# A float32 two-block kernel: table comparisons ahead of the weight split, another spread of gathers, early loads and a re-divided exit norm in the first expert stage

## The chip, the cores and the metric

The kernel runs on one core of a Trainium2 chip. The metric is the device time of one execution in microseconds. Times are the kernel before's own: 3791.73 us is the median of three runs (3785.59 to 3792.56).

## The reference, cut to what matters

Two blocks run one after the other on 256 latent tokens of width 1024, in float32. The first has two layers: an mLSTM and window-attention mixer and then a gated linear attention mixer, each followed by a layer norm and a product-key expert layer (PEER). In the first layer the 256 context tokens pass through it as well. The change is in the first layer's expert part and in the norm behind it:

```python
def block(hb):                                   # _peer: 128 tokens, 8 heads
    q = (hb @ wq).reshape(tc, PEER_HEADS, 2, PEER_HALF)
    s = jnp.einsum('thpk,hpnk->thpn', q, keys)   # 128 keys in each half
    s_top, i_top = lax.top_k(s, PEER_TOPK)       # 16 of 128
    cand = s_top[:, :, 0, :, None] + s_top[:, :, 1, None, :]
    best, pos = lax.top_k(cand.reshape(tc, PEER_HEADS, -1), PEER_TOPK)
    ...
    act = jax.nn.gelu(jnp.einsum('td,thed->the', hb, u[eid]), approximate=False)
    return jnp.einsum('the,thed->td', g * act, v[eid])
...
x = _layernorm(DEEPNORM_ALPHA * x + g2 * f_lat, ln_w[layer, 1], ln_b[layer, 1])
hl = x * (1.0 + sc1) + sh1                       # the next layer's modulation
```

## The kernel before, in words

The first layer's expert stage (`first_experts`) handles four tiles of 128 tokens. Three (the dense ones, DW = 384 tokens) are computed against all 128 x 128 experts. The fourth (SPARSE = 3) gathers its 128 chosen expert rows for each token instead.

The **up phase** has 128 rounds of one expert row of 128 experts. In round r TensorE does 24 products (`products_u`: 8 chunks by 3 passes, since a float32 weight is split in a high and a low part). ScalarE rounds the raw weights three rounds ahead (`split_high(r + 3)`, tile expert_high), VectorE subtracts to get the rest (`split_low(r + 3)`, tile expert_ring_low). ScalarE also takes the gelu of each result.

Beside this VectorE runs the top-16 **selection** of the four tiles, and behind it the **gathered** tile's work (`sparse`): 128 multiply-reduces on gathered u rows and 128 multiply-adds on gathered v rows. Both are generators whose steps bear a nominal price in ns; each round adds a budget (EARLY_NS, TABLE_NS, and DOWN_NS in the down phase) and steps are taken until it is used up. GpSimd issues the gathers as slots come free (3 for u, 4 for v).

From round 32 on each up round also makes a **table group** of four tokens' pair weights, 96 groups in all. VectorE compares indices (`equal`), ScalarE scales one half (`shares`, tile hot_weighted, four instructions), TensorE multiplies the two (`table_of`, 4 products), ScalarE moves the result out (`table_out`), and SyncE stores a block of four groups in HBM. In both kernels a group's `equal` and `shares` are done in the round before its products: `equal(r + 1 - 32)` stands in VectorE's round r.

The **down phase** has 128 rounds of 18 products of 512 columns (`products_v`). VectorE multiplies gelu and pair weight (`weigh`), which are loaded back from HBM (`load_ge`: four rounds at a time; `load_w`: eight rounds). KEPT = 4 gelu rows never leave SBUF. The **exit stage** (`gla_front`) then applies gate and layer norm, turns the rows, and makes the next mixer's queries and keys.

Every engine works its own instructions off in order, and waits for the others through semaphores. ScalarE's round r before is: gelu(r), split_high(r + 3), shares of the next round's group, table_out of the last round's.

## Time and profile before

| | |
|---|---|
| median of three runs | 3791.73 us |
| the profiled execution | 3789.86 us, its span 3787.8 us |
| busy | TensorE 94%, its weight loads 83%, VectorE 72%, ScalarE 45%, GpSimd 10% |
| up phase | 488.2 to 1209.0 us |
| down phase | 1232.3 to 1791.2 us |
| exit stage's end | 1857.4 us |

The stage of the change takes 1369 us of the span. Times in the trace are microseconds from the span's start. TensorE counts as busy while a matmul's modelled window is open, and neighbouring windows overlap, so that short waits do not show in its busy share.

### The profile page before, as it was taken

What the parts mean: (1) busy time and instruction counts of PE and PEld (TensorE: products, weight loads), DVE (VectorE), ACT (ScalarE), POOL (GpSimd) and SP (SyncE); (2) the same over time, 40 slices, a digit from 0 to 9 for tenths busy, and PEclk for the clock granted to TensorE, in tenths of its full rate; (3) what the DMA queues carried; (4) which work ended last, traced back from release to release, by engine and by line L of the source; (5) the groups of instructions that cost most, each with busy time, mean ns of one, the idle gap of its engine ahead of it and who ended that gap; (6) DMA issues with size and microseconds to landing.
All of it is one profiled execution on the core that took longest, in us unless ns stands there. A gap on an engine that the chain in (4) does not pass through costs nothing. (4 is left out here: it accounts for less than half of the span.)

```text
span 3787.8 us, 56067 instructions
## 1 busy us (share of the span) xinstructions
PE 3556.8 (94%) x21807; PEld 3153.1 (83%) x21807; DVE 2732.2 (72%) x5456; ACT 1689.3 (45%) x3029; POOL 395.3 (10%) x282
## 2 busy tenths in 40 slices
PE   7999999999997999998699999999997899989899
PEld 5777998999897877887577999998886888988798
DVE  4557366878786888888546797778887767766775
ACT  4344233555554333333434444443334535564554
POOL 0000000000454343343200000000000000000000
PEclk9999999999999999999899999999998999999999
DMA  5133366544899999998213575556665213442243
GB/s 229 63 132 133 114 244 253 186 168 167 324 352 346 332 390 365 369 381 310 85 51 145 184 231 186 167 184 229 251 242 187 112 72 146 181 169 90 83 173 139
DMA packets 181767, 773.02 MB, mean 204 GB/s; under 512 B 22976, under 2 KB 70592, under 8 KB 131584
## 3 DMA queue, kind: packets, MB, share of 16 engines
q1 hardware_dynamic: 144640, 635.20, 46.3%
q0 software_dynamic: 36864, 134.23, 9.4%
q8 instruction: 175, 2.87, 0.3%
q14 instruction: 88, 0.72, 0.1%
HBM read 699.38 MB, written 69.99 MB: 203 GB/s over the span
## 5 line engine op out<-in xcount | busy, mean ns | idle before, releaser
L2907 DVE TENSOR_TENSOR expert_ring_low<-expert_ring,expert_high 128x1024 fp32r<-128x1024 f32 x256 | 312.9, 1222 | 169.9 <-ACT expert_high L3236 166.6
L2192 ACT ACTIVATE expert_high<-expert_ring 128x1024 fp32r<-128x1024 f32 x256 | 270.6, 1057 | 211.3 <-PE ps L2119 211.3
L1922 DVE TENSOR_TENSOR expert_ring_low<-expert_ring,expert_high 128x1024 fp32r<-128x1024 f32 x256 | 311.7, 1219 | 70.7 <-ACT expert_high L2192 70.7
L3133 PE MATMUL ps<-hidden_high,expert_high 128*128 128x384 f32 x1024 | 353.7, 345 | 0.0
L3135 PE MATMUL ps<-hidden_high,expert_ring_low 128*128 128x384 f32 x1024 | 344.2, 336 | 0.0
L3134 PE MATMUL ps<-hidden_low,expert_high 128*128 128x384 f32 x1024 | 343.8, 336 | 0.0
L3236 ACT ACTIVATE expert_high<-expert_ring 128x1024 fp32r<-128x1024 f32 x256 | 270.0, 1055 | 118.0 <-PE ps L3170 112.5
L3424 POOL DMA_INDIRECT x<-in_peer_rows,spots x128 | 181.4, 1417 | 1107.7 <-DVE spots L2979 605.0
L2088 PE MATMUL ps<-peer_hT_high_peer,expert_high 128*128 128x256 f32 x1024 | 293.9, 287 | 0.6 <-DVE expert_ring_low L1922 0.5
L2090 PE MATMUL ps<-peer_hT_high_peer,expert_ring_low 128*128 128x256 f32 x1024 | 287.0, 280 | 0.0
L2089 PE MATMUL ps<-peer_hT_low,expert_high 128*128 128x256 f32 x1024 | 287.0, 280 | 0.0
L3170 PE MATMUL ps<-expert_high,weighted_high 128*128 128x512 f32 x768 | 242.4, 397 | 43.0 <-DVE weighted_low L3064 42.8
L3170 PE MATMUL ps<-expert_ring_low,weighted_high 128*128 128x512 f32 x768 | 240.0, 394 | 0.0
L3170 PE MATMUL ps<-expert_high,weighted_low 128*128 128x512 f32 x768 | 239.4, 393 | 0.0
L3250 ACT ACTIVATE hot_weighted<-equal,pair_table 128x128 f32<-128x128 f32 x384 | 122.8, 390 | 240.7 <-DVE equal L3040 240.7
L3170 PEld LDWEIGHTS ps<-expert_high,weighted_high 128*128 128x128 f32 x768 | 145.7, 191 | 77.1 <-DVE weighted_low L3064 23.9
L3430 POOL DMA_INDIRECT chosen_v<-in_peer_v,spots x128 | 182.2, 1423 | 210.1 <-DVE x L3030 195.8
L5520 PE MATMUL ps<-hT_high,units_high 128*128 128x256 f32 x704 | 200.1, 284 | 0.0
L5520 PE MATMUL ps<-hT_low,units_high 128*128 128x256 f32 x704 | 199.5, 283 | 0.0
L5520 PE MATMUL ps<-hT_high,weight_ring_low 128*128 128x256 f32 x704 | 199.4, 283 | 0.0
L2088 PEld LDWEIGHTS ps<-peer_hT_high_peer,expert_high 128*128 128x128 f32 x1024 | 194.3, 190 | 1.2 <-DVE expert_ring_low L1922 1.2
L2089 PEld LDWEIGHTS ps<-peer_hT_low,expert_high 128*128 128x128 f32 x1024 | 194.6, 190 | 0.0
(777 smaller groups left out, 9762.4 us busy)
## 6 DMA issues: line engine op xcount, KB each, us to landing
expert_ring<-in_peer_u SPq DMA_DIRECT2D x128, 1024.0 KB
expert_ring<-in_peer_v SPq DMA_DIRECT2D x128, 1024.0 KB
weight_ring<-in_ffn_w_up SPq DMA_DIRECT2D x22, 2048.0 KB, 7.5
weight_ring<-in_w_in SPq DMA_DIRECT2D x14, 2048.0 KB, 7.3
weight_ring<-in_w_mod SPq DMA_DIRECT2D x12, 2048.0 KB, 7.5
mod_slot<-in_w_mod SPq DMA_DIRECT2D x12, 2048.0 KB, 10.5
pair_weights<-pair_weights_out SPq DMA_DIRECT2D x24, 1024.0 KB
gelu_first<-gelu_out SPq DMA_DIRECT2D x62, 384.0 KB
```

Of the source, the lines that this page charges most:

```text
L1922: dve.tensor_tensor(piece(low, n), piece(raw, n), high[:, n % LEAD, :].bitcast(F32), ALU.subtract).then_inc(low_done, 1)
L2088: pe.matmul(o, b[:, s], hT_h[:, c, :], start=(c == 0), stop=False)
L2089: pe.matmul(o, b[:, s], hT_l[:, c, :], start=False, stop=False)
L2090: mm = pe.matmul(o, lo[:, s], hT_h[:, c, :], start=False, stop=(c == DC - 1))
L2192: act.activation(high[:, n % LEAD, :], piece(raw, n), ACT.Identity).then_inc(high_done, 1)
L2907: dve.tensor_tensor(self.piece(G.e_low, n), self.piece(G.e_raw, n), G.e_high[:, n % LEAD, :].bitcast(F32), ALU.subtract).then_inc(self.S.l ...
L3133: pe.matmul(o, b[:, s], B.hs[0][:, c, 0:DW], start=(c == 0), stop=False)
L3134: pe.matmul(o, b[:, s], B.hs[1][:, c, 0:DW], start=False, stop=False)
L3135: mm = pe.matmul(o, lo[:, s], B.hs[0][:, c, 0:DW], start=False, stop=(c == DC - 1))
L3170: mm = pe.matmul(G.ps[:, 2 * t + h, :], (B.ah, B.al)[x][:, r % 3, t * P:(t + 1) * P], v[y][:, h * 512:(h + 1) * 512], start=(r == 0 and (x ...
L3236: act.activation(G.e_high[:, n % LEAD, :], self.piece(G.e_raw, n), ACT.Identity).then_inc(S.high_done, 1)
L5520: mm = pe.matmul(G.ps[:, k % 8, 0:SEQ], w[x][:, c, q * P:(q + 1) * P], self.hT[y][:, c, :], start=(c == 0 and (x, y) == PASSES[0]), stop=( ...
```

## The change

- EARLY_NS goes from 2600 to 3900, TABLE_NS from 2300 to 3300 while selection lasts, and 2200 is the up rounds' budget for gathered work after it (PICKS_NS), with none from round 120 on. DOWN_NS goes from 1700 to 1450. Counted through the code, the selection's last step moves from round 82 to round 54. By the end of the up phase 47 u rows and 37 v rows of the gathered tile had been used before; now it is about 63 and 53.
- VectorE does `equal` ahead of `split_low`, and ScalarE does `shares` ahead of `gelu` and `split_high`.
- Twelve even rounds from 60 to 82 make two table groups, so the last group falls in round 115 and not in round 127.
- Loads of gelu and pair weights for the down phase are issued behind round 125 of the up phase, not behind its end. 20 gelu rows stay in SBUF (STAY), not 4. The first down round takes tiles 1 and 2 first, and waits for the last gelu only ahead of tile 0.
- x and the key weights are loaded during the last down rounds. The query weights are split in down rounds 120 to 123 by ScalarE and VectorE, not in the exit stage by ScalarE and GpSimd.
- In the exit stage VectorE makes scale and shift, ScalarE applies them (`normed`). The norm's w and b are folded into the modulation (`hidden_scales`), and the kept x gets them off the turned path (`keep`). Key weights are split by VectorE, not GpSimd.

```diff
-EARLY_NS, TABLE_NS, DOWN_NS = 2600, 2300, 1700
+EARLY_NS, TABLE_NS, PICKS_NS, DOWN_NS = 3900, 3300, 2200, 1450
+PAUSE_FROM = 120
+STAY, RING = 20, 4
+DOUBLED = range(60, 84, 2)
+TABLE_ROUND = [r for r in range(TABLES_AT, N_KEYS) for _ in range(2 if r in DOUBLED else 1)][0:TABLES]
...
+    def up_budget(self, r):
+        if "selected" not in self.at:
+            return EARLY_NS if r < TABLES_AT - 1 else TABLE_NS
+        return PICKS_NS if r < PAUSE_FROM else 0
...
             at["now"] = r
+            for g in self.tables_in(r + 1):
+                self.equal(dve, g)
             if r < N_KEYS - 1:
                 self.split_low(dve, r + LEAD)
-            if 0 <= r + 1 - TABLES_AT < TABLES:
-                self.equal(dve, r + 1 - TABLES_AT)
-            left += EARLY_NS if r < TABLES_AT - 1 else TABLE_NS
+            left += self.up_budget(r)
...
         for r in range(N_KEYS):
+            if r == N_KEYS - 1:
+                self.high_weights(act, 0)
+                self.high_weights(act, 1)
+            for g in self.tables_in(r + 1):
+                self.shares(act, g)
             self.gelu(act, r)
             if r in (0, 2):
                 keep_rows(r // 2)
             self.split_high(act, r + LEAD)
-            if 0 <= r + 1 - TABLES_AT < TABLES:
-                self.shares(act, r + 1 - TABLES_AT)
...
-            if r > TABLES_AT:
-                self.table_out(act, r - TABLES_AT - 1)
+            for g in self.tables_in(r - 1):
+                self.table_out(act, g)
...
-        pe.wait_ge(S.gelu_done, N_KEYS)
+        pe.wait_ge(S.gelu_done, N_KEYS - 1)
...
+            if p == UNITS_U - 2:
+                assert stored == BLOCKS
+                sp.wait_ge(S.table_ready, DT)
+                for b in range(2):
+                    sp.wait_ge(self.ge_stored[b], 16 * (N_KEYS - STAY) // (2 * UJ))
+                self.load_ge(sp, 0)
+                self.load_ge(sp, 1)
+                for b in range(2):
+                    sp.wait_ge(self.w_stored[b], 16 * BLOCKS // 2)
+                self.load_w(sp, 0)
+                self.load_w(sp, 1)
...
             if r == N_KEYS - E_SLOTS:
+                sp.wait_ge(S.aw_done, self.weights_end(W_LOADS - 2))
+                sp.dma_start(B.x_last[:, :], G.x_spill[:, SPARSE, :]).then_inc(S.x_landed, 16)
+                sp.wait_ge(S.dotted, PAIRS)
+                sp.dma_start(G.x[:, 0:SPARSE, :], G.x_spill[:, 0:SPARSE, :]).then_inc(S.x_landed, 16)
                 G.ws.refill(sp, S.pv_done, (N_KEYS - E_SLOTS,))
+            if r == N_KEYS - UJ:
+                sp.wait_ge(S.aw_done, N_KEYS)
+                sp.dma_start(G.front.k.raw[:, :, :], G.front.k.src).then_inc(S.k_landed, 16)
         G.ws.refill(sp, S.pv_done, (N_KEYS, N_KEYS, N_KEYS))
-        sp.wait_ge(S.dotted, PAIRS)
-        sp.dma_start(G.x[:, 0:SPARSE, :], G.x_spill[:, 0:SPARSE, :]).then_inc(S.x_landed, 16)
...
             def second(t):
-                z, s = F.z[:, t % 2, :], F.st[:, t, :]
+                s = F.st[:, t, :]
                 dve.wait_ge(std_ready, t + 1)
                 step(dve.reciprocal(s[:, 15:16], s[:, 14:15]))
-                step(dve.scalar_tensor_tensor(z, z, s[:, 12:13], F.rows_w[:, :], ALU.subtract, ALU.mult))
                 step.wait()
-                dve.scalar_tensor_tensor(G.x[:, t, :], z, s[:, 15:16], F.rows_b[:, :], ALU.mult, ALU.add).then_inc(x_normed, 1)
+                dve.scalar_tensor_tensor(s[:, 14:15], s[:, 12:13], -1.0, s[:, 15:16], ALU.mult, ALU.mult).then_inc(scales_ready, 1)
...
+            def normed(t):
+                act.wait_ge(scales_ready, t + 1)
+                act.activation(zs[t], zs[t], ACT.Identity, scale=F.st[:, t, 15:16], bias=F.st[:, t, 14:15]).then_inc(z_normed, 1)
```

First VectorE, in two neighbouring table rounds with gathered work, of the kernel before: the subtraction of a weight's high part, the comparison, then steps of the gathered tile.

```order
L2907 TENSOR_TENSOR expert_ring_low<-expert_ring,expert_high 128x1024
L3040 TENSOR_TENSOR equal_4885<-iota,pair_table_4910 128x1024
L3009 SCALAR_TENSOR_TENSOR x,dots_4914<-x,hidden_rows_4887 128x1024
L2907 TENSOR_TENSOR expert_ring_low<-expert_ring,expert_high 128x1024
L3040 TENSOR_TENSOR equal_4885<-iota,pair_table_4910 128x1024
L3030 SCALAR_TENSOR_TENSOR x<-chosen_v_4882,coefs_4916,x 128x1024
L3009 SCALAR_TENSOR_TENSOR x,dots_4914<-x,hidden_rows_4887 128x1024
```

The same engine and work in the changed kernel, two rounds again:

```order
L3053 TENSOR_TENSOR equal_4885<-iota,pair_table_4911 128x1024
L2920 TENSOR_TENSOR expert_ring_low<-expert_ring,expert_high 128x1024
L3043 SCALAR_TENSOR_TENSOR x<-chosen_v_4882,coefs_4917,x 128x1024
L3022 SCALAR_TENSOR_TENSOR x,dots_4915<-x,hidden_rows_4887 128x1024
L3053 TENSOR_TENSOR equal_4885<-iota,pair_table_4911 128x1024
L2920 TENSOR_TENSOR expert_ring_low<-expert_ring,expert_high 128x1024
```

The comparison has moved from behind the subtraction to ahead of it, so that it now stands directly behind the gathered steps of the round before.

ScalarE in two neighbouring table rounds of the kernel before (gelu, rounding of a weight, the four scaled comparisons, the table's way out):

```order
L3243 ACTIVATE gelu_out_4911<-ps 128x384
L3236 ACTIVATE expert_high<-expert_ring 128x1024
L3250 ACTIVATE hot_weighted_4886<-equal_4885,pair_table_4910 128x128 x4
L3259 ACTIVATE pair_weights_out_4884<-ps 128x128x4
L3243 ACTIVATE gelu_out_4911<-ps 128x384
```

And in the changed kernel:

```order
L3292 ACTIVATE hot_weighted_4886<-equal_4885,pair_table_4911 128x128 x4
L3285 ACTIVATE gelu_out_4912<-ps 128x384
L3278 ACTIVATE expert_high<-expert_ring 128x1024
L3301 ACTIVATE pair_weights_out_4884<-ps 128x128x4
L3292 ACTIVATE hot_weighted_4886<-equal_4885,pair_table_4911 128x128 x4
```

The four scaled comparisons have moved ahead of the gelu and of the rounding in their round.

SyncE around its last store of pair weights, before:

```order
L3333 DMA expert_ring<-in_peer_v 128x2048
L3409 DMA pair_weights<-pair_weights_out_4884 128x2048
L3333 DMA expert_ring<-in_peer_v 128x2048
L3409 DMA pair_weights<-pair_weights_out_4884 128x2048
L3339 DMA gelu_in_4883<-gelu_first 128x1536 x2
L3347 DMA pair_weights_in_4906<-pair_weights 128x24x64
L3347 DMA pair_weights_in_4906<-pair_weights 128x24x128
```

And now:

```order
L3382 DMA expert_ring<-in_peer_u 128x2048 x2
L3464 DMA pair_weights<-pair_weights_out_4884 128x2048
L3382 DMA expert_ring<-in_peer_u 128x2048
L3382 DMA expert_ring<-in_peer_v 128x2048 x3
L3388 DMA gelu_in_4883<-gelu_first 128x1536 x2
L3396 DMA pair_weights_in_4906<-pair_weights 128x24x64
L3396 DMA pair_weights_in_4906<-pair_weights 128x24x128
L3382 DMA expert_ring<-in_peer_v 128x2048 x3
```

The first down loads of gelu and pair weights now follow a load of expert rows some rounds behind the last store, where they followed the last store at once.

## Rows read from the trace of the kernel before

**Rows 1.** Busy time by stretch (start:end length, busy by engine, PEclk, DMA share, GB/s).
```profile
488.20:663.05 174.85, 174.85 (x1106) 154.73 (x1105) 116.98 (x437) 59.43 (x84) 0.00 (x0) 1.00 0.70 257
663.05:802.11 139.06, 131.94 (x769) 125.19 (x768) 115.75 (x281) 79.04 (x172) 3.57 (x3) 0.99 0.49 176
802.11:1143.36 341.25, 328.17 (x1928) 312.73 (x1927) 265.42 (x439) 188.68 (x427) 99.01 (x64) 0.99 0.73 268
1143.36:1209.00 65.64, 64.12 (x377) 60.45 (x375) 53.74 (x58) 35.95 (x84) 32.91 (x22) 1.00 0.96 346
1232.30:1791.20 558.90, 539.19 (x2336) 442.46 (x2336) 479.19 (x644) 198.13 (x267) 223.97 (x165) 0.98 0.97 358
```

**Rows 2.** Waits in the up rounds ahead of the tables (total, times, longest).
```profile
ACT gelu_out L3243 <- PE ps L3135: 104.2, 31, 4.7
```

**Rows 3.** The gelu's own rows in the table rounds, and its waits.
```profile
L3243 ACT ACTIVATE gelu_out<-ps x71: 469/472/491, 806.2 to 1203.3; 128x384 f32<-128x384 f32 x71
...
  PE ps L3135: 0.2, 1
```

**Rows 4.** Timeline of VectorE over one table round (start, length, instruction, idle before).
```profile
1199.28 1.23 DVE L2907 TENSOR_TENSOR expert_ring_low<-expert_ring,expert_high 128x1024 fp32r<-128x1024 f32 x1 [1.96 <-ACT expert_high L3236]
1200.42 1.22 DVE L3040 TENSOR_TENSOR equal<-iota,pair_table 128x1024 f32<-128x1024 f32 x1
1201.56 1.22 DVE L3009 SCALAR_TENSOR_TENSOR x<-x,hidden_rows 128x1024 f32<-128x1024 f32 x1
...
1202.70 1.28 DVE L3030 SCALAR_TENSOR_TENSOR x<-chosen_v,coefs,x 128x1024 f32<-128x1024 f32 x1
1204.79 1.23 DVE L2907 TENSOR_TENSOR expert_ring_low<-expert_ring,expert_high 128x1024 fp32r<-128x1024 f32 x1 [0.81 <-ACT expert_high L3236]
```

**Rows 5.** Timeline of ScalarE over the same round.
```profile
1201.67 1.28 ACT L3250 ACTIVATE hot_weighted<-equal,pair_table 128x128 f32<-128x128 f32 x4 [2.43 <-DVE equal L3040]
1202.86 0.57 ACT L3259 ACTIVATE pair_weights_out<-ps 128x512 f32<-128x512 f32 x1
1203.34 0.47 ACT L3243 ACTIVATE gelu_out<-ps 128x384 f32<-128x384 f32 x1
1203.71 1.05 ACT L3236 ACTIVATE expert_high<-expert_ring 128x1024 fp32r<-128x1024 f32 x1
```

**Rows 6.** Timeline of TensorE, a table round after a stall.
```profile
924.61 1.05 PE L3158 MATMUL ps<-hot_weighted,equal 128*128 128x128 f32 x8
925.42 0.42 PE L3133 MATMUL ps<-hidden_high,expert_high 128*128 128x384 f32 x1
...
929.68 1.27 PE L3158 MATMUL ps<-hot_weighted,equal 128*128 128x128 f32 x8
```

**Rows 7.** Busy time over ten table rounds with selection work.
```profile
835.16:890.28 55.12, 54.57 (x322) 51.67 (x321) 47.53 (x169) 30.84 (x70) 0.00 (x0) 1.00 0.51 188
```

**Rows 8.** SyncE's issue of the first two pair-weight loads.
```profile
1220.91 7.00 SPq L3347 DMA_DIRECT2D pair_weights_in<-pair_weights  x2
```

**Rows 9.** VectorE at the change of phase.
```profile
1230.37 0.56 DVE L3058 TENSOR_TENSOR weighted<-gelu_out,pair_weights_in 128x384 f32<-128x384 f32 x1 [18.50 <-DMA pair_weights_in<-pair_weights]
```

**Rows 10.** Waits in the down phase.
```profile
DVE weighted L3058 <- DMA gelu_in<-gelu_first: 58.3, 18, 7.4
...
PE ps L3170 <- DVE weighted_low L3064: 19.5, 9, 5.2
```

**Rows 11.** The exit: SyncE's load of x.
```profile
1792.10 0.42 SPq L3401 DMA_DIRECT2D x<-x_spill  x1
```

**Rows 12.** The exit: VectorE's first instruction.
```profile
1807.86 2.35 DVE L3945 TENSOR_TENSOR norm_z<-ps,gate_row 128x1024 f32<-128x1024 f32 x2 [21.47 <-PEq L120]
```

**Rows 13.** The exit: TensorE's first transposes.
```profile
1824.90 3.45 PE L3903 MATMUL ps<-ident,x 128*128 128x128 f32 x16 [33.74 <-DVE x L3966]
```

**Rows 14.** TensorE's clock behind an idle of 2.08 us and one of 1.89 us.
```profile
1571.90:1575.30 3.40, 3.40 (x8) 2.72 (x9) 3.37 (x5) 1.47 (x2) 1.02 (x2) 0.51 0.99 402
1641.00:1644.40 3.40, 3.40 (x15) 2.80 (x16) 3.37 (x5) 1.48 (x2) 1.01 (x2) 1.00 0.97 404
```

More of the change, by code:

```diff
@@ L2886, in mod_unit, with tables_in @@
         return next((u for u in range(self.mod.hi) if 3 + 5 * u // 2 == r), None)
+    def tables_in(self, r):
+        return [g for g in range(TABLES) if TABLE_ROUND[g] == r]
     def weights_of(self, r):
@@ L3108, in run @@
         dve.wait_ge(S.summed, PAIRS)
+        dve.wait_ge(S.shifts_set, 2)
+        dve.wait_ge(S.q_low, QUARTERS)
 class ExpertsTensor(Experts):
@@ L3166, in products_v @@
         v = (G.e_high[:, n % LEAD, :], self.piece(G.e_low, n))
-        for t in range(DT):
+        for t in (1, 2, 0):
+            if r == 0 and t == 0:
+                pe.wait_ge(S.gelu_done, N_KEYS)
             for x, y in PASSES:
@@ L3914, in rows @@
                 mm.then_inc(k_ready, 1)
-            pe.wait_ge(x_normed, PT)
-            for q in range(QUARTERS):
-                turn(0, q)
+            for t in range(PT):
+                pe.wait_ge(z_normed, t + 1)
+                for q in range(QUARTERS):
+                    if t == 0 and q == 2:
+                        pe.wait_ge(y_used, 1)
+                    turn(0, t, q)
             pe.wait_ge(y_used, PT + 1)
             for q in range(QUARTERS):
-                pe.wait_ge(q_low, q + 1)
                 pe.wait_ge(h_low, q + 1)
@@ L3974, in _ @@
             gated(0)
+            first(0)
             gated(1)
-            first(0)
+            dve.wait_ge(y_used, 2)
+            second(0)
             first(1)
-            second(0)
+            gated(2)
             second(1)
-            dve.wait_ge(x_normed, 2)
-            gated(2)
-            gated(3)
             for q in range(QUARTERS):
                 hidden_low(0, q)
+            for q in range(QUARTERS):
+                dve.wait_ge(k_high, q + 1)
+                dve.tensor_tensor(F.k.low[:, 2 * q:2 * q + 2, :], F.k.raw[:, 2 * q:2 * q + 2, :],
+                                  F.k.high[:, 2 * q:2 * q + 2, :].bitcast(F32), ALU.subtract).then_inc(k_low, 1)
             first(2)
+            gated(3)
+            second(2)
             first(3)
-            second(2)
             second(3)
+            keep(0)
+            keep(1)
             dve.wait_ge(gate_high, 1)
@@ L3992, in _ @@
                 hidden_low(1, q)
+            step.wait()
         @block.scalar
@@ L4030, in _ @@
             std(2)
+            normed(2)
+            for h in range(2):
+                query_out(h)
             std(3)
-            for h in range(H_C):
+            normed(3)
+            for h in range(2, H_C):
                 query_out(h)
```

165 lines of the change are left out of this document (91 added, 74 removed).

## The prediction

> **What bounds the kernel now.** I read the timeline by rounds first, then the waits, then the timelines of two engines against each other. By busy time TensorE is the bound of the up phase: in the 341.25 us from VectorE's round 55 to its round 115 it is busy for 328.17 [rows 1]. The waits say otherwise. Ahead of the tables ScalarE's gelu waits for TensorE 31 times, 104.2 us in all [rows 2]; there TensorE does set the pace. From 802 to 1207 us the same gelu runs 71 times and waits for TensorE once, for 0.2 us [rows 3]. Nobody in the table rounds waits for TensorE. When shares are ready early, a table round takes it 5.07 us, from one group of table products (924.61) to the next (929.68) [rows 6]; yet the usual round takes 5.51.
>
> Those 5.51 us are a loop between VectorE and ScalarE [rows 4, 5]. I follow it from start to start: subtraction at 1199.28 to comparison at 1200.42, 1.14; to the first share at 1201.67, 1.25; four shares to the table's way out at 1202.86, 1.19; to the gelu at 1203.34, 0.48; to the rounding at 1203.71, 0.37; to the next subtraction at 1204.79, 1.08. Sum 5.51. The gathered steps (1201.56 to 1203.98) lie beside ScalarE's half of the loop, and VectorE still idles 0.81 us. That is the cover they have now.
>
> **The up phase.** The change reorders both engines, and I trace the new loop in the program order. Comparison, then (ScalarE) shares, then gelu, then rounding, then (VectorE) subtraction, then the picks of the round, and only then the next comparison. Each arrow is either a semaphore or the order of one engine, so nothing runs beside anything except the table's way out. ScalarE can't round weight r + 3 until it has done the shares, the shares need the comparison, and the comparison stands behind the picks. No buffer loosens it. By the pieces above: comparison to share 1.25, shares 1.19, gelu 0.37, rounding 1.08, subtraction 1.14 make 5.03, and now the picks P are added, which were free while they fitted beside ScalarE.
>
> - Rounds 0 to 30 have no tables and the old order. Selection costs 1.08 of its nominal: ten rounds with a budget of 2300 keep VectorE busy for 47.53 us [rows 7], 4.75 each, less 2.28 for subtraction and comparison is 2.47. With 3900 a round is 1.14 + 4.2 = 5.35 us, against 663.05 - 488.20 over 31 rounds, 5.64, by the profile's window [rows 1]. I take nothing, at most 5 us.
> - Rounds 31 to 54 hold the rest of the selection. 24 x 3300 is 79.2 us nominal, of which two placeholders of 4.95 hold no work: 69.3 x 1.08 = 75. With 24 x 5.03 = 121 that is 196 us, against 139.1 [rows 1]: **+57**.
> - Rounds 55 to 114 are gathered work. A budget of 2200 buys 1.76 steps of nominal 1250; a u step takes 1.14 (1201.56 to 1202.70), a v step 1.2 after the overlap [rows 4], so P = 1.76 x 1.17 = 2.06 and the loop is 7.09. 60 rounds make 425; twelve have a second group, whose shares add 1.19 each, 14. 440 against 341.3 [rows 1]: **+98**.
> - Rounds 115 to 127 have no comparison left. TensorE's products alone are 5.07 less the 0.81 between its table products and the next product (924.61 to 925.42) [rows 6], 4.26, or a little less. 12 such rounds are 51 us, where the stretch now takes 65.6 [rows 1]: **-15**.
>
> The up phase grows by 140 us. A rule of the Trainium skill speaks for the opposite. "Perfetto Trace Analysis", section "Identifying the Most-Contended Engine", tells one to find the engine with the highest occupancy and optimise that first, with weight-load busy time for TensorE. Here weight loads fill 312.73 of 341.25 us, so by it TensorE is the limit and lengthening a VectorE to ScalarE chain would be hidden; the sum would be that of the first rival below. The gelu row speaks against it.
>
> **From up to down.** SyncE issues the first pair weights at 1220.91 [rows 8], VectorE gets them at 1230.37 after 18.50 us of idle [rows 9], and TensorE starts at 1232.3, 23.3 after its last table product. Now the loads go out two rounds of 4.2 us ahead of the end, behind a unit and two gelu loads; 2 us of issue and the same 9.5 to land put the weights 3 us behind the end, and the first product at 5 (1.93 from weighing to product). **-18**, between -12 and -23.
>
> **The down phase.** TensorE is busy for 539.19 of 558.90 us at a clock of 0.98 [rows 1]: 19.7 idle, and 2% at the lower level cost about 6 more in work that ran at half speed. The idle comes from VectorE, whose `weigh` waited 18 times and 58.3 us for gelu rows, and which passed 19.5 of it on [rows 10]. Queues run at a share of 0.97 and 358 GB/s, 200 MB in all. Of 256 gathered steps 172 fall here now, 140 afterwards: 32 fewer gathers of 128 rows of 4 KB and 4 fewer gelu loads of 0.8 MB, 20 MB or 10% less. VectorE gets 0.24 us of slack per round too. I take two thirds of 26: **-18**, between 0 and -26. Query splits in rounds 120 to 123 add 1.1 us to a VectorE that by then has no gathered steps left.
>
> **The exit.** x is issued at 1792.10, behind three weight units [rows 11]; VectorE starts at 1807.86 after 21.47 us of idle [rows 12], 16.7 behind the last product. Afterwards x and keys are issued 16 and 8 us ahead of the last product, and the start is at about 3: -14. From there to the first transpose is 17.0 us now [rows 12, 13]. In the new order the chain for tile 0 is gate 1.2, x added 1.2, statistics 1.7, gate of tile 1 1.2, scale 0.3, `normed` 1.1, and tile 1 comes 4.4 behind it: its transposes at 11, the queries about 7 earlier, and the second pair of tiles gains the same. **-21** in all, between -15 and -27.
>
> **Sum:** 140 - 18 - 18 - 21 = +83 on the profiled execution's 3789.9, hence 3873. The median of the three runs lies 1.9 above that execution, so 3875.
>
> **Rivals.** *TensorE is the bound after all, or the picks find cover again.* Table rounds then fall to 5.07, 96 x 0.44 = 42 us gained, with the other three 57: 3691, faster. For it stands the busy share, against it the gelu that never waits. It needs P + 5.03 under 5.07, almost no picks in a table round. The sum of all parts turns at a P of 1.34: at 0.48 the loop is the 5.51 of before, and the other parts, 18 + 18 + 21 + 15, pay for 0.86 more in each of 84 rounds. 6%.
> *The clock.* TensorE will idle 2 us in each round of 7.1, 3 in selection rounds. Behind an idle of 2.08 us the granted clock was 0.51 over the next 3.4 us (1.2 GHz for nearly all of it), behind one of 1.89 it was 1.00 [rows 14]. Such a drop costs 1.7 us, and 5.07 + 1.7 = 6.8 is still under 7.09, so it would be hidden. If it stayed at 1.2 GHz the round would be 10.1, +3 on 84 rounds, 4130. The Trainium skill's "TensorE: Matmul & The Clock Gate", section "HAM oscillation", tells of such a case, bursts with a pause between them that each begin at the lower clock; that is this rival, by my rows the hidden kind. 6% for a cost of over 40 us.
> *The early loads buy little*, since the down phase's queues stay full and weights land late: up to 57 us come back, 3930 at most, some 3900. 12%.
> *Forecast:* 75%. Its own range is 3850 to 3900. 1% is left for no change.
>
> The range for 8 in 10 takes in the third rival's half and a loop 0.3 us shorter or longer over 84 rounds (25 us): 3835 to 3915. A measurement of this kernel can tell 0.2%, 7.6 us, from no change. Faster 0.06, same 0.01, slower 0.93.
>
> **What would show it.** Right: TensorE's table products 7 us apart in rounds 55 to 114 and over 8 in rounds 31 to 54; the rounding's row following the gelu, the subtraction waiting for the rounding in every round, `equal` never waiting; the up phase ending near 1350. Then 5 us to the first down product, fewer waits for gelu rows, and an exit stage 20 us shorter. Wrong: table rounds still at 5.5, or gelu waiting for TensorE again, which would mean that the loop has slack that I don't see; PEclk well under 1 in the table slices would be the second rival.

## The result, and the profile after

The changed kernel takes 3870.39 us (median of 4 runs, 3867.9 to 3873.97), the kernel before 3789.94 (3785.59 to 3792.56) on the same chip. The ratio is 1.0214, 95% interval 1.0196 to 1.0232: slower by 80 us, clear of the spread between runs (the interval takes in 1.02), where 3875 us had been forecast. The profiled execution took 3868.84 us, its span 3867.0.

The same stretches as in [rows 1], now of the changed kernel (start:end length, busy by engine, PEclk, DMA share, GB/s); each up stretch after the first begins with VectorE's subtraction of rounds 31, 55 and 115:

```profile
488.20:668.60 180.40, 179.49 (x1133) 159.17 (x1133) 158.36 (x620) 63.03 (x91) 3.46 (x3) 1.00 0.72 264
668.60:865.80 197.20, 150.24 (x776) 144.36 (x775) 128.84 (x322) 79.02 (x173) 1.68 (x1) 0.87 0.31 116
865.80:1302.80 437.00, 355.39 (x1997) 341.37 (x1996) 278.59 (x302) 205.22 (x484) 154.94 (x109) 0.93 0.76 270
1302.80:1350.00 47.20, 47.19 (x273) 46.87 (x271) 25.40 (x28) 16.33 (x23) 16.15 (x11) 1.00 0.79 292
1356.30:1895.90 539.60, 529.70 (x2336) 436.68 (x2336) 448.75 (x601) 201.18 (x271) 161.55 (x133) 1.00 0.94 342
```

Against [rows 1] the stretches change by +5.5, +58.1, +95.8, -18.4 and -19.3 us. The change of phase, 23.3 us before, is the 6.3 from 1350.0 to 1356.3: -17. The two table stretches cost 154 us, everything else together gives 75 back.

The +5.5 us of the first stretch are not TensorE's. ScalarE's gelu of round 30, which waits for TensorE's product, begins at the same time in both kernels, first before, then changed:

```profile
653.54 0.49 ACT L3243 ACTIVATE gelu_out<-ps 128x384 f32<-128x384 f32 x1 [2.72 <-PE ps L3135]
```
```profile
653.41 0.49 ACT L3285 ACTIVATE gelu_out<-ps 128x384 f32<-128x384 f32 x1 [2.72 <-PE ps L3175]
```

What comes later is the border of the stretch, VectorE's subtraction of round 31 (668.6 instead of 663.05): VectorE has lost part of the lead with which it used to enter the table rounds.

One table round on VectorE, which answers to [rows 4], and the same round on ScalarE, which answers to [rows 5] (start, length, instruction, idle before):

```profile
1199.37 1.23 DVE L2920 TENSOR_TENSOR expert_ring_low<-expert_ring,expert_high 128x1024 fp32r<-128x1024 f32 x1 [2.67 <-ACT expert_high L3278]
1200.51 1.22 DVE L3022 SCALAR_TENSOR_TENSOR x<-x,hidden_rows 128x1024 f32<-128x1024 f32 x1
...
1201.66 1.28 DVE L3043 SCALAR_TENSOR_TENSOR x<-chosen_v,coefs,x 128x1024 f32<-128x1024 f32 x1
1202.86 1.22 DVE L3053 TENSOR_TENSOR equal<-iota,pair_table 128x1024 f32<-128x1024 f32 x1
1206.74 1.23 DVE L2920 TENSOR_TENSOR expert_ring_low<-expert_ring,expert_high 128x1024 fp32r<-128x1024 f32 x1 [2.67 <-ACT expert_high L3278]
```
```profile
1204.11 1.28 ACT L3292 ACTIVATE hot_weighted<-equal,pair_table 128x128 f32<-128x128 f32 x4 [4.29 <-DVE equal L3053]
1205.29 0.47 ACT L3285 ACTIVATE gelu_out<-ps 128x384 f32<-128x384 f32 x1
1205.66 1.05 ACT L3278 ACTIVATE expert_high<-expert_ring 128x1024 fp32r<-128x1024 f32 x1
1206.61 0.58 ACT L3301 ACTIVATE pair_weights_out<-ps 128x512 f32<-128x512 f32 x1
```

The round is 7.37 us, and it can be added up by walking from row to row: subtraction to u step 1.14, u step to v step 1.15, v step to comparison 1.20, comparison to first share 1.25, shares to gelu 1.18, gelu to rounding 0.37, rounding to the next subtraction 1.08. While VectorE picks, ScalarE stands still (4.29 us), and while ScalarE works, VectorE does (2.67). Before, the picks (the steps of selection and of gathered work that a round's budget buys) lay beside ScalarE's half, and only 0.81 us of VectorE's time was idle.

The waits from 866 to 1299 us say that the subtraction waits for the rounding in all 59 rounds of the window, and that TensorE now waits for the shares (total, times, longest):

```profile
DVE expert_ring_low L2920 <- ACT expert_high L3278: 157.8, 59, 2.7
...
PE ps L3198 <- ACT hot_weighted L3292: 61.0, 41, 2.2
PEld ps L3198 <- ACT pair_weights_out L3301: 22.7, 11, 2.7
```

The change of phase, SyncE's issues and VectorE's first weighing, which answer to [rows 8, 9]:

```profile
1342.14 0.83 SPq L3388 DMA_DIRECT2D gelu_in<-gelu_first  x2
1343.07 8.35 SPq L3396 DMA_DIRECT2D pair_weights_in<-pair_weights  x2
```
```profile
1354.31 0.56 DVE L3087 TENSOR_TENSOR weighted<-gelu_out,pair_weights_in 128x384 f32<-128x384 f32 x1 [5.75 <-DMA pair_weights_in<-pair_weights]
```

The weights are issued 7 us ahead of the end and used 4.3 behind it; VectorE's idle time falls from 18.50 to 5.75.

The waits of the down phase, which answer to [rows 10]:

```profile
DVE weighted L3087 <- DMA gelu_in<-gelu_first: 50.0, 17, 6.7
```

They shrink little. TensorE's idle time in the phase is nevertheless 9.9 us (539.60 - 529.70) where it was 19.7, and its busy time is 9.5 us less at a clock of 1.00 instead of 0.98.

The exit, SyncE, VectorE and TensorE, which answers to [rows 11 to 13]:

```profile
1880.16 0.43 SPq L3450 DMA_DIRECT2D x<-x_spill  x1
```
```profile
1897.53 1.23 DVE L4009 TENSOR_TENSOR norm_z<-ps,gate_row 128x1024 f32<-128x1024 f32 x1 [10.92 <-PEq L120]
```
```profile
1904.62 1.97 PE L3963 MATMUL ps<-ident,norm_z 128*128 128x128 f32 x8 [8.60 <-ACT norm_z L4078]
```

VectorE starts 1.6 us behind the last product (16.7 before), and the first transposes come 7.1 us behind that start (17.0 before). The next stage's first load is issued at 1939.68, 43.7 us behind the last product, where the exit stage ended 66.2 behind it: -22.5. Another 3 us come off in the stages behind.

### The profile page after: what moved, and what is told of

Its sections match the earlier page's. It is cut to its first block and busy times, and to the rows that moved or that the text cites. A ratio compares the mean times of both kernels' runs of the same rounds, so it can differ in the third digit from the quotient of the medians.

```text
span 3867.0 us, 56069 instructions
## 1 busy us (share of the span) xinstructions
PE 3578.5 (93%) x21807; PEld 3185.3 (82%) x21807; DVE 2730.3 (71%) x5467; ACT 1691.7 (44%) x3033; POOL 344.2 (9%) x274
## 5 line engine op out<-in xcount | busy, mean ns | idle before, releaser
L3173 PE MATMUL ps<-hidden_high,expert_high 128*128 128x384 f32 x1024 | 368.0, 359 | 0.0
L3174 PE MATMUL ps<-hidden_low,expert_high 128*128 128x384 f32 x1024 | 357.1, 349 | 0.0
L3175 PE MATMUL ps<-hidden_high,expert_ring_low 128*128 128x384 f32 x1024 | 356.4, 348 | 0.0
L3292 ACT ACTIVATE hot_weighted<-equal,pair_table 128x128 f32<-128x128 f32 x384 | 121.4, 390 | 341.2 <-DVE equal L3053 341.2
L3479 POOL DMA_INDIRECT x<-in_peer_rows,spots x128 | 170.1, 1329 | 1099.7 <-ACT mod_next L2378 558.8
L3198 PE MATMUL ps<-hot_weighted,equal 128*128 128x128 f32 x768 | 127.5, 315 | 129.5 <-ACT hot_weighted L3292 108.9
L3198 PEld LDWEIGHTS ps<-hot_weighted,equal 128*128 128x128 f32 x768 | 112.8, 207 | 149.6 <-issue 126.9
L3173 PEld LDWEIGHTS ps<-hidden_high,expert_high 128*128 128x128 f32 x1024 | 205.5, 201 | 0.8 <-issue 0.8
L3174 PEld LDWEIGHTS ps<-hidden_low,expert_high 128*128 128x128 f32 x1024 | 204.8, 200 | 0.0
L3175 PEld LDWEIGHTS ps<-hidden_high,expert_ring_low 128*128 128x128 f32 x1024 | 203.2, 198 | 0.0
```

The costliest lines, as they stand in the source:

```text
L3173: pe.matmul(o, b[:, s], B.hs[0][:, c, 0:DW], start=(c == 0), stop=False)
L3174: pe.matmul(o, b[:, s], B.hs[1][:, c, 0:DW], start=False, stop=False)
L3175: mm = pe.matmul(o, lo[:, s], B.hs[0][:, c, 0:DW], start=False, stop=(c == DC - 1))
```

## Experiments

All stage times below are read from the traces as in the windows above, VectorE's subtractions as borders. The last column counts the gathered steps that begin on VectorE in the down phase.

| kernel | us | rounds 31-54 | 55-114 | 115-127 | change of phase | down phase | gathered steps in it |
|---|---|---|---|---|---|---|---|
| before | 3790 | 139.1 | 341.3 | 65.6 | 23.3 | 558.9 | 172 |
| changed | 3870 | 197.2 | 437.0 | 47.2 | 6.3 | 539.6 | 140 |
| e1 shares behind | 3691 | 134.1 | 320.2 | 49.4 | 6.3 | 540.7 | 140 |
| e2 compare first on before | 3730 | 121.4 | 305.5 | 60.1 | 23.8 | 557.1 | 172 |
| e3 both first on before | 3935 | 183.7 | 431.0 | 78.2 | 23.8 | 556.6 | 172 |
| e4 old order on changed | 3737 | 145.7 | 356.0 | 48.6 | 6.3 | 538.3 | 140 |
| e5 weights first | 3685 | 134.1 | 317.4 | 49.3 | 2.4 | 542.6 | 140 |
| e6 fewer picks | 3851 | 197.2 | 402.7 | 48.3 | 6.5 | 558.6 | 172 |
| e7 old budgets | 3728 | 121.3 | 319.1 | 49.3 | 6.3 | 560.5 | 175 |
| e8 even budgets | 3684 | 123.6 | 326.6 | 49.3 | 6.2 | 535.0 | 133 |
| e9 fuller VectorE | 3688 | 134.1 | 325.2 | 49.3 | 6.1 | 541.8 | 140 |
| e11 exit loads late | 3716 | 134.1 | 321.3 | 49.3 | 6.2 | 542.5 | 140 |
| e12 combined | 3680 | 124.2 | 322.9 | 49.3 | 4.8 | 536.8 | 132 |
| e13 combined, pause | 3684 | 124.3 | 328.2 | 49.3 | 2.5 | 541.9 | 140 |

My theory was the loop: the two reorders together put the picks into a chain through VectorE and ScalarE. The rivals were that larger budgets, doubled groups or the clock make the up phase longer whatever the order, and that TensorE bounds the kernel anyway.

**e1: the shares behind the gelu again, in the changed kernel.**

```diff
@@ ScalarE, changed kernel
-            for g in self.tables_in(r + 1):
-                self.shares(act, g)
             self.gelu(act, r)
...
             self.split_high(act, r + LEAD)
+            for g in self.tables_in(r + 1):
+                self.shares(act, g)
```

> The changed kernel with one edit: ScalarE takes the shares of the next table behind the gelu and the rounding of its round again, as before the change. VectorE keeps the comparison first, and budgets, doubled groups, early loads and exit stay. My theory: the change is slower only because both engines were reordered, which ties comparison, shares, rounding, subtraction and picks into one loop of 5.03 us plus the picks. With ScalarE's order back the comparison waits for nothing that ScalarE does in the same round, and neither engine's own work fills a round: TensorE paces the gathered rounds at about 5.07 us (measured 6.2 to 7.4 in the changed kernel), and rounds 31 to 54 are paced by VectorE's own work (1.14 + 1.14 + 3.56 of picks, some 5.85 us, against 8.2 in the changed kernel). From round 31 to the end of the up phase that is 24 x 5.85 + 60 x 5.1 + 12 x 2 for the doubled groups + 51 = some 520 us instead of 681; total 3690 to 3710 us. Rival: the larger budgets, the doubled groups or the lower clock make the up phase longer, whatever the order; then the time stays within 20 us of the changed kernel's 3870.

Measured: 3690.88 us (3688.46 to 3691.83), ratio to before 0.9741 (0.9725 to 0.9757). Its up phase by stretch, and two waits of rounds 55 to 114:

```profile
666.30:800.40 134.10, 124.97 (x762) 121.45 (x763) 127.11 (x322) 79.52 (x172) 0.75 (x1) 1.00 0.49 172
800.40:1120.60 320.20, 315.11 (x2011) 313.62 (x2010) 277.81 (x302) 207.57 (x488) 162.32 (x110) 1.00 0.97 367
1120.60:1170.00 49.40, 49.35 (x285) 49.03 (x283) 25.53 (x26) 16.84 (x25) 15.57 (x10) 1.00 0.81 311
```
```profile
ACT gelu_out L3285 <- PE ps L3175: 61.9, 40, 2.0
DVE expert_ring_low L2920 <- ACT expert_high L3278: 25.7, 31, 4.8
```

One moved pair of lines takes 180 us off. Budgets and doubled groups are those of the slow kernel, so they are not the cause. The gelu waits for TensorE again, 40 times, which is the sign that TensorE sets the pace. From round 31 to the end it is 503.7 us, where I had said 520: rounds 31 to 54 came out at 5.59 and not 5.85, which is 6 us, and rounds 55 to 114 at 320.2 us and not 330, another 10.

**e2 and e3: the reorders one by one, in the kernel before.**

```diff
@@ VectorE, kernel before (e2 and e3)
+            if 0 <= r + 1 - TABLES_AT < TABLES:
+                self.equal(dve, r + 1 - TABLES_AT)
             if r < N_KEYS - 1:
                 self.split_low(dve, r + LEAD)
-            if 0 <= r + 1 - TABLES_AT < TABLES:
-                self.equal(dve, r + 1 - TABLES_AT)
@@ ScalarE, kernel before (e3 only)
+            if 0 <= r + 1 - TABLES_AT < TABLES:
+                self.shares(act, r + 1 - TABLES_AT)
             self.gelu(act, r)
...
             self.split_high(act, r + LEAD)
-            if 0 <= r + 1 - TABLES_AT < TABLES:
-                self.shares(act, r + 1 - TABLES_AT)
```

> The kernel before with one edit: VectorE's comparison stands ahead of its subtraction in a round, ScalarE's order is as it was. My theory: the 5.51 us of a table round are a loop that goes through both engines (subtraction, comparison, shares, gelu, rounding). With the comparison first it is cut, and TensorE's 5.07 us set the round: 96 rounds x 0.44 = 35 to 42 us less, 3748 to 3756 us. Rival, after the share of busy time: TensorE already sets the pace, and the time stays at 3790 within 8 us.

> The kernel before with the two reorders of the change and nothing else (comparison ahead of the subtraction on VectorE, shares ahead of the gelu on ScalarE), with the budgets of before (2300 in table rounds). My theory: the picks leave their cover. The loop is 5.03 us + P, and P is 1.08 x 2300 = 2.5 us in selection rounds and 1.84 x 1.17 = 2.15 us in gathered ones: 7.2 to 7.5 us a round in 84 to 96 table rounds instead of 5.51, +145 to +175 us, 3935 to 3965 us. Rival: the order costs nothing by itself and the larger budgets of the change do; then it stays within 20 us of 3790.

Measured: e2 3730.31 us (3728.63 to 3737.51), ratio 0.9853 (0.9836 to 0.9869); e3 3935.35 (3933.64 to 3939.39), ratio 1.0392 (1.0375 to 1.0410). Rounds 31 to 54 and 55 to 114 of e2, then of e3:

```profile
663.30:784.70 121.40, 121.27 (x767) 120.98 (x766) 114.69 (x281) 80.13 (x173) 4.12 (x3) 1.00 0.61 200
784.70:1090.20 305.50, 304.63 (x1925) 303.69 (x1925) 264.69 (x440) 190.94 (x427) 94.67 (x64) 1.00 0.81 299
```
```profile
662.70:846.40 183.70, 147.96 (x798) 141.26 (x797) 115.72 (x280) 78.97 (x174) 3.68 (x3) 0.92 0.37 138
846.40:1277.40 431.00, 346.93 (x1928) 331.91 (x1927) 265.48 (x440) 188.72 (x428) 84.76 (x64) 0.94 0.60 215
```

In e2 a table round is 5.06 and 5.09 us (121.4 / 24 and 305.5 / 60), the 5.07 that [rows 6] gave for TensorE alone, and weight loads fill 303.69 of 305.50 us. In e3 it is 7.65 and 7.18, just outside the 7.2 to 7.5 that had been worked out. So the comparison alone gains 58 us and the shares on top of it lose 205. e2 gained more than the 35 to 42 us expected: I had counted 0.44 us a round from the usual round of 5.51, and the mean before was 5.80 and 5.69 (139.1 / 24 and 341.3 / 60).

The fourth combination, shares first with the comparison behind the subtraction, wasn't tried, as it can't end: ScalarE's rounding of weight r + 3 would stand behind shares that need a comparison, and that comparison behind the subtraction that needs the rounding.

**e4: both old orders in the changed kernel.**

```diff
@@ VectorE and ScalarE, changed kernel
-            for g in self.tables_in(r + 1):
-                self.equal(dve, g)
             if r < N_KEYS - 1:
                 self.split_low(dve, r + LEAD)
+            for g in self.tables_in(r + 1):
+                self.equal(dve, g)
...
-            for g in self.tables_in(r + 1):
-                self.shares(act, g)
             self.gelu(act, r)
...
             self.split_high(act, r + LEAD)
+            for g in self.tables_in(r + 1):
+                self.shares(act, g)
```

> The changed kernel with both engines' old order (subtraction, then comparison; gelu and rounding, then shares). Budgets, doubled groups, early loads and exit are as changed. My theory: the loop is again the 5.51 us of before where the picks fit beside ScalarE's half (gathered rounds). In rounds 31 to 54 VectorE's own 1.14 + 1.14 + 3.56 = 5.85 us set the pace. Up phase: 24 x 5.85 + 60 x 5.51 + 14 for doubled groups + 51 = 536 us from round 31 on instead of 546 (before: 139 + 341 + 66) or 681 (changed). With 60 us less at the transition, in the down phase and at the exit the total is 3725 to 3750 us. Rival: the up phase's growth belongs to the budgets, and it stays over 3830 us.

Measured: 3737.27 us (3732.16 to 3746.36), ratio 0.9874 (0.9853 to 0.9894). The reorders thus cost 133 us in the changed kernel and 147 in the kernel before (e3). The rest of the change gains 51 us with the old orders (e4 against the kernel before) and 65 with the new ones (the changed kernel against e3). The up phase from round 31 on took 550 us instead of the 536 expected; rounds 55 to 114 make 11 of these 14 us, at 5.93 and not 5.51 a round, and no run shows why.

**e6: fewer picks in the loop.**

```diff
-EARLY_NS, TABLE_NS, PICKS_NS, DOWN_NS = 3900, 3300, 2200, 1450
+EARLY_NS, TABLE_NS, PICKS_NS, DOWN_NS = 3900, 3300, 1600, 1750
```

> The changed kernel with both reorders kept and only the budgets of gathered steps changed: 1600 instead of 2200 ns a round in the up phase (from the end of selection to round 119), 1750 instead of 1450 in the down phase, so some 31 of 256 gathered steps move to the down phase. My theory: in the reordered kernel the picks stand inside the loop, each at full price. The rounds from 55 to 114 have 1.28 steps instead of 1.76, 0.48 x 1.17 = 0.56 us less a round: 437 us become 403. The down phase gives back part of it, with the 172 steps that it had before: + 5 to 15. Total 3840 to 3855 us. Rival: the rounds of 7 us are set by something else (the clock, the doubled groups, the way through three engines); then the stretch stays within 8 us of 437 and the total doesn't fall.

Measured: 3851.07 us (3847.94 to 3860.48), ratio 1.0163 (1.0146 to 1.0180). Rounds 55 to 114, and the down phase:

```profile
867.60:1270.30 402.70, 342.46 (x1991) 329.28 (x1990) 244.29 (x257) 205.03 (x483) 121.41 (x80) 0.96 0.73 257
1325.10:1883.70 558.60, 541.81 (x2336) 444.08 (x2336) 484.80 (x651) 202.66 (x273) 229.59 (x165) 0.97 0.97 361
```

Steps on u rows (L3022) and on v rows (L3043) in that stretch, of the changed kernel and then of e6:

```profile
865.80:1302.80 437.00, 70.83 (x116) 0.93 0.76 270
865.80:1302.80 437.00, 60.26 (x47) 0.93 0.76 270
```
```profile
867.60:1270.30 402.70, 52.54 (x86) 0.96 0.73 257
867.60:1270.30 402.70, 42.17 (x33) 0.96 0.73 257
```

A u step leaves two instructions in the trace, a v step one. So the stretch has 76 gathered steps (43 and 33) where the changed kernel has 105 (58 and 47), and 34.3 us less: 1.18 each, the full price of a step. With the picks off the path, removing them would have moved nothing.

The single rounds say the same. In the changed kernel the rounds of this stretch with one step and no second group take 6.20 us in the mean (11 rounds), which is 5.03 + 1.17, and those with two steps 7.41 (36 rounds). In e4, where the old orders let the picks lie beside ScalarE's work, they take 6.02 and 5.98, in e1 4.88 and 5.01. One more step costs 1.2 us inside the loop and next to nothing outside it. The down phase of e6 gives back 19.0 us, more than the 5 to 15 expected.

**e7 and e9: what made the down phase shorter.** e7 changes the budgets of the kernel of e1:

```diff
-EARLY_NS, TABLE_NS, PICKS_NS, DOWN_NS = 3900, 3300, 2200, 1450
+EARLY_NS, TABLE_NS, PICKS_NS, DOWN_NS = 2600, 2300, 2300, 1700
```

e9 cuts its rounding rest in three:

```diff
-        dve.tensor_tensor(B.al[:, r % 3, :], B.aw[:, :], B.ah[:, r % 3, :].bitcast(F32), ALU.subtract).then_inc(S.aw_split, 1)
+        for o in range(0, DW, P):
+            mm = dve.tensor_tensor(B.al[:, r % 3, o:o + P], B.aw[:, o:o + P], B.ah[:, r % 3, o:o + P].bitcast(F32), ALU.subtract)
+        mm.then_inc(S.aw_split, 1)
```

> The kernel of 3691 us (changed, ScalarE's shares behind the gelu) with the budgets of before: 2600 in rounds 0 to 30, 2300 in table rounds, 2300 for gathered steps, 1700 in the down phase; selection ends later and some 30 more gathered steps fall into the down phase, whose 20 kept gelu rows, early loads and exit stay. It tells apart what bought the 18 us of the down phase: fewer gathers there, or four fewer gelu loads. The up phase should lose 3 us in rounds 0 to 30 and 12 in rounds 31 to 54, as in the kernel before with the comparison first. Theory 1, mine (traffic): gathers are 16 of the 20 MB that left the down phase, so it grows from 540.7 by 12 to 14 us, and the total is 3686 to 3692. Theory 2 (gelu rows): it grows by less than 5 us, and the total is 3676 to 3682.

> The kernel of 3691 us (changed, ScalarE's shares behind the gelu) with VectorE's rounding rest of a down-phase round (weighted_low, 128x384, 0.55 us) issued as three pieces of 128x128. Work and data are the same. By the two rows 128x384 at 0.553 and 128x1024 at 1.223 us an operation has some 0.15 us that doesn't depend on its size, so VectorE gets about 0.3 us more in each of 128 rounds: about what the budget of 1700 instead of 1450 added in the kernel before. No transfer changes. It tells apart why the down phase was 18 us shorter. Theory 1 (VectorE's slack): with a full VectorE every late gelu row reaches TensorE, and the phase grows from 540.7 by 12 to 20 us: total 3703 to 3711. Theory 2 (traffic, on which my 'two thirds of 26' rested): the loads and gathers set it; the phase grows by less than 4 us and the total stays under 3696.

Measured: e7 3727.93 us (3724.82 to 3729.63), ratio 0.9838 (0.9822 to 0.9855); e9 3688.35 (3687.91 to 3696.57), ratio 0.9736 (0.9721 to 0.9751). The down phase of e1, of e7 and of e9:

```profile
1176.30:1717.00 540.70, 531.24 (x2336) 437.92 (x2336) 448.52 (x601) 201.59 (x271) 162.62 (x133) 0.99 0.94 342
```
```profile
1159.60:1720.10 560.50, 538.86 (x2336) 441.69 (x2336) 487.26 (x660) 202.41 (x272) 234.74 (x172) 0.98 0.98 358
```
```profile
1182.30:1724.10 541.80, 533.79 (x2336) 439.48 (x2336) 466.41 (x855) 201.31 (x271) 142.59 (x133) 0.99 0.94 341
```

e9 gives VectorE 18 us more work in the phase (466.41 against 448.52), of the 31 by which the phase before was fuller [rows 1], and lengthens it by 1, less than kernels with equally many steps differ by (538.3 to 542.6): as far as that reaches, VectorE's slack isn't what made the gain. e7 and e6 keep 20 gelu rows but gather about as much in the phase as the kernel before (175 and 172 steps, 172 before, 140 in e1): 560.5 and 558.6 us, as before. So four fewer gelu loads buy nothing that shows, and the gathered steps make the whole 19 us, some 0.6 us each. All the kernels of the table bear this out: 132 or 133 steps go with 535.0 to 536.8 us, 140 with 538.3 to 542.6, and 172 to 175 with 556.6 to 560.5, whether 4 gelu rows are kept or 20. That it is their traffic, as theory 2 of e9 has it, is what is left: the DMA share falls from 0.97 to 0.94 with them, but no run changed traffic alone. e7's total missed both theories (3686 to 3692, or 3676 to 3682). A round's budget of 1700 has room for 1.36 steps, 174 in 128 rounds; 187 were left, and the last ones ran behind the last product, until 1758 us, so that the exit's first step came 38 us behind the last product (1758.26 against 1720.2) and not 1.6. I hadn't counted the steps.

**e5: the pair weights issued first** (in the kernel of e1).

```diff
@@ SyncE, in the last round but one of the up phase
-                self.load_ge(sp, 0)
-                self.load_ge(sp, 1)
...
                 self.load_w(sp, 0)
                 self.load_w(sp, 1)
+                self.load_ge(sp, 0)
+                self.load_ge(sp, 1)
```

> The changed kernel with ScalarE's shares behind the gelu again (the kernel of 3691 us) and one more edit: at the transition SyncE issues the two loads of pair weights ahead of the two loads of gelu rows. There VectorE waited 5.83 us for pair_weights_in; the first down product came 6.4 us after the up phase's last. Two gelu loads of 0.8 MB each stand ahead of the weights. Theory: they cost the weights 0.9 us of issue and some 2 to 4 us on the transfer engines; the gap becomes 3 to 5 us and the time 3686 to 3690 us. Rival: the weights' own issue and landing set the gap; it shrinks by 0.9 us at most, and the total can't be told from 3691.

Measured: 3684.81 us (3681.15 to 3689.95), ratio 0.9730 (0.9714 to 0.9746), whose interval overlaps that of e1. SyncE, then VectorE's first weighing:

```profile
1158.25 5.61 SPq L3396 DMA_DIRECT2D pair_weights_in<-pair_weights  x2
1163.95 4.59 SPq L3388 DMA_DIRECT2D gelu_in<-gelu_first  x2
```
```profile
1166.58 0.56 DVE L3087 TENSOR_TENSOR weighted<-gelu_out,pair_weights_in 128x384 f32<-128x384 f32 x1 [1.90 <-DMA pair_weights_in<-pair_weights]
```

The idle of 5.83 us falls to 1.90, and the gap from 6.3 to 2.4, four times the 0.9 us of issue: the gelu loads did stand in the weights' way. In the total (3684.81 against 3690.88 us) it can't be told.

**e11: the exit's loads late** (in the kernel of e1; keys too).

```diff
@@ SyncE, down phase
             if r == N_KEYS - E_SLOTS:
-                sp.wait_ge(S.aw_done, self.weights_end(W_LOADS - 2))
-                sp.dma_start(B.x_last[:, :], G.x_spill[:, SPARSE, :]).then_inc(S.x_landed, 16)
-                sp.wait_ge(S.dotted, PAIRS)
-                sp.dma_start(G.x[:, 0:SPARSE, :], G.x_spill[:, 0:SPARSE, :]).then_inc(S.x_landed, 16)
                 G.ws.refill(sp, S.pv_done, (N_KEYS - E_SLOTS,))
-            if r == N_KEYS - UJ:
-                sp.wait_ge(S.aw_done, N_KEYS)
-                sp.dma_start(G.front.k.raw[:, :, :], G.front.k.src).then_inc(S.k_landed, 16)
         G.ws.refill(sp, S.pv_done, (N_KEYS, N_KEYS, N_KEYS))
+        sp.wait_ge(S.aw_done, self.weights_end(W_LOADS - 2))
+        sp.dma_start(B.x_last[:, :], G.x_spill[:, SPARSE, :]).then_inc(S.x_landed, 16)
+        sp.wait_ge(S.dotted, PAIRS)
+        sp.dma_start(G.x[:, 0:SPARSE, :], G.x_spill[:, 0:SPARSE, :]).then_inc(S.x_landed, 16)
+        sp.wait_ge(S.aw_done, N_KEYS)
+        sp.dma_start(G.front.k.raw[:, :, :], G.front.k.src).then_inc(S.k_landed, 16)
```

> The kernel of 3691 us with the exit's loads of x, of its last tile and of the key weights issued behind the last weight units again, as the kernel before did with x. The exit norm keeps its new order. The changed kernel's exit was 25 us shorter by the trace (first transposes 8.6 instead of 33.7 us behind the last down product), and I had put 14 of it on these loads and 7 on the shared norm. Expected: VectorE starts some 16 us behind the last product instead of 1.6; total 3703 to 3708 us. If the shared norm made most of the difference, the loads are worth less than 7 us and the total is under 3698. If the keys, now behind x, are waited for as well, it is over 3712.

Measured: 3716.33 us (3715.64 to 3718.55), ratio 0.9813 (0.9798 to 0.9828). VectorE's first step of the exit:

```profile
1744.10 1.22 DVE L4008 TENSOR_TENSOR norm_z<-ps,gate_row 128x1024 f32<-128x1024 f32 x1 [31.22 <-PEq L120]
```

It comes 23.3 us behind the last product (1720.8), 6.6 later than in the kernel before, whose keys were loaded inside the exit. The loads of x and of the keys are issued at 1722.5 and 1723.2, and from issue to landing they take, x first:

```profile
DMA to landing us min/median/max: 16.2/16.2/16.2
```
```profile
DMA to landing us min/median/max: 20.4/20.4/20.4
```

So x is there at 1738.7, the keys at 1743.6, and VectorE starts 0.5 us behind the keys. That is the case of over 3712: the stage also waits for the keys. Against e1 the start comes 22 us later and the total is 25 us longer. About 5 of the 22 us are the keys', and 17 are left for x and its last tile, which the kernel before loads early; against the kernel before, the trace had shown 15 for the earlier start.

**e8, e12 and e13: toward the best version.** All have e1's order; e12 and e13 also e5's.

```diff
# e8
-EARLY_NS, TABLE_NS, PICKS_NS, DOWN_NS = 3900, 3300, 2200, 1450
+EARLY_NS, TABLE_NS, PICKS_NS, DOWN_NS = 3900, 2600, 2600, 1350
# e12
+EARLY_NS, TABLE_NS, PICKS_NS, DOWN_NS = 3900, 2700, 2400, 1350
+PAUSE_FROM = 124
# e13
+EARLY_NS, TABLE_NS, PICKS_NS, DOWN_NS = 3900, 2700, 2400, 1450
+PAUSE_FROM = 120
```

> The kernel of 3691 us with the selection's table rounds at 2600 instead of 3300 ns, gathered rounds at 2600 instead of 2200, down phase at 1350 instead of 1450. A round then holds 2.28 us of subtraction and comparison and at most 2.8 of picks, 5.1 us on VectorE, just TensorE's own 5.07. Theory: rounds 31 to 54 fall from 134 to 122 or 123 us (VectorE was over TensorE there), rounds 55 to 114 stay near 320, some seven gathered steps leave the down phase: 3676 to 3682 us. Rival: selection's budget costs nothing, since the rounds are paced by the chain through both engines; then the time stays at 3691, or the fuller gathered rounds make it longer.

> The best of the runs so far put together: the changed kernel with ScalarE's shares behind the gelu, pair weights ahead of the gelu rows at the transition, budgets of 2700 (table rounds of the selection), 2400 (gathered rounds) and 1350 (down phase), and gathered steps up to round 123 instead of 119. From the kernel of 3691: -7 in rounds 31 to 54, 0 to +3 in rounds 55 to 114, -4 at the transition, -5 to -8 in the down phase, where some 127 steps are left. 3670 to 3680 us. Rival: the gathers of rounds 120 to 123 meet the first pair weights and the down phase is bound by something else than its gathered steps; then it is no better than 3684.

> The combined kernel of 3680 us with the last gathered step before the transition at round 119 again (instead of 123) and 1450 instead of 1350 in the down phase. In the combined kernel the first down product came 4.8 us after the up phase's end, with pair weights issued first and no pause of the gathers; with the pause it was 2.4. Theory: the gathers of rounds 120 to 123 held up the pair weights; with the pause the gap is 2.4 again, the down phase 3 to 5 us longer for some 8 more gathered steps, the total 3676 to 3684 us, not to be told from 3680. Rival: the pause isn't what made 2.4 us, and the gap stays near 4.8.

Measured: e8 3684.19 us (3681.74 to 3687.13), ratio 0.9728 (0.9712 to 0.9744); e12 3679.76 (3672.38 to 3681.08), 0.9708 (0.9695 to 0.9721); e13 3684.07 (3677.39 to 3687.25), 0.9718 (0.9704 to 0.9732). Of e8, rounds 31 to 54 and 55 to 114:

```profile
667.50:791.10 123.60, 120.90 (x761) 120.32 (x761) 115.77 (x313) 80.40 (x172) 0.00 (x0) 1.00 0.57 187
791.10:1117.70 326.60, 316.68 (x2012) 314.91 (x2012) 293.11 (x321) 209.48 (x488) 182.12 (x116) 0.99 0.95 368
```

Rounds 31 to 54 lost 10.5 us as worked out, but the fuller gathered rounds gave 6.4 of it back, so the median of e8 missed its 3676 to 3682. e12 fell into its 3670 to 3680, and e13 ended at the upper edge of its 3676 to 3684. e13 set the pause back and the gap was 2.5 instead of 4.8 us, as the theory had it; the issue of the two loads of pair weights fell from 8.42 to 5.66 us. Its down phase is 5 us longer with 8 more gathered steps, and the totals of the two can't be told apart. All three, like e1, beat both kernels; e12 is 2.9% under the kernel before.

## Why the prediction was right, and where it wasn't

- **What bounds the kernel.** Right. In e2 the loop is open and the rounds fall to TensorE's 5.07; the weight loads then fill 99% of the stretch, where they filled 92% before [rows 1].
- **Rounds 31 to 54**, +57: +58.1. **Rounds 55 to 114**, +98: +95.8. The formula 5.03 + P holds: 60 x 5.03 + 105 steps x 1.17 + 14 for the second groups is 439, against 437.0. e6 and the single rounds confirm the price of a step, e3 the loop with other budgets.
- **Rounds 115 to 127**, -15: -18.4. **Rounds 0 to 30**, nothing, at most 5: +5.5. The term at nothing had a reason, but a misread one: the 5.64 us a round that VectorE's 5.35 was to fit under came from a window that begins 7.9 us ahead of the subtraction of round 0 (496.1), and from there the 31 rounds take 5.38. TensorE's own rounds 0 to 30 did not get longer; VectorE lost its lead. With the old budget (e2, e7) the border comes 3 us earlier than in e1. The other 2 or 3 us come only with both reorders on top of the new budget (the changed kernel and e6; e3, with the old budget, has nothing of it), and no run says why.
- **From up to down**, 5 us and -18: 6.3 and -17. The weights landed 4 us behind the end and not 3; e5 shows that the gelu loads ahead of them stood in their way, and e13 that gathers do too.
- **The down phase**, -18: -19.3. The size was right and half the reason fell. I credited four fewer gelu loads and VectorE's slack; e6, e7 and e9 leave the gathered steps, and whether it is their traffic stays open. Of the 19.3 us 9.5 are TensorE's busy time at a higher clock, where I had 6. That term was worked out wrongly: a mean of 0.98 between full clock and half means some 4% of 558.9 us at the lower level, 22 us, of which half, 11 us, is lost.
- **The exit**, -14 and -7: the start came -15.1, the chain from there -7.3; another 3 us behind it weren't in the sum.
- **The rivals.** *TensorE as the bound* fell in e1 and e2. That e1 took just the 3691 us of this rival is chance: it has other budgets and rounds of other lengths than the rival's sum. The Trainium skill's rule to go by the highest occupancy ("Perfetto Trace Analysis", "Identifying the Most-Contended Engine") pointed to TensorE both times: in e2 its weight loads at 99% do set the pace, and at 92% before they didn't, and there the measurement decides. *The clock* as a cost fell too. The sign named for it was there, as the mean granted clock sank to 0.87 and 0.93 in the table stretches, and TensorE was busy for 355.39 us where e1 needs 315.11 for the same products; but the loop adds up without it, so it was hidden. *Early loads that buy little* fell with the 17 and 15 us.

## What to carry to other kernels

Before the order of two in-order engines is changed, write down one round of both in program order and follow the semaphores around until you are back where you began. Work that stands on that closed path, as the picks did between the subtraction and the next comparison, is paid in full; work that one engine does while the path runs through the other is free, as long as it fits. Each reorder has to be judged with the other one: compare first gained 58 us, shares first on top of it lost 205. A share of busy time of 92% is no proof of a bound: look at whether anyone waits for that engine.

## What the runs showed of the hardware that I had not expected

- SyncE's issue of two loads of pair weights took 7.00 us before [rows 8], 8.35 in the changed kernel behind two gelu loads, and 5.61 ahead of them (e5). The two gelu loads took 0.83 us ahead of the weights and 4.59 behind them. So each pair takes longer when it stands behind the other. With the weights first but gathers going on until round 123 (e12) their issue took 8.42 us again, and 5.66 with the pause (e13).
- An operation of VectorE cut into three of 128x128 cost 0.286 us each by its rows, and in the phase of 128 rounds 18 us, 0.14 a round. The 0.3 us that I had estimated from the lengths of rows counts what neighbouring rows overlap: rows of 1.22 us start 1.14 apart, and two more borders of 0.08 each make up the difference.
